# Two rows of x in tiles of their own, and a first down projection that waits bank by bank

### What is the reference?

```python
ALPHA = 2.0 ** 0.25                       # x: (8, 2048, 1024), per core (2048, 1024)
mixed = gate_a * (attn @ w_attn_br) + gate_b * (y_s @ w_ssm_br)
mix_out = mixed @ w_out                   # w_out: 1024 x 1024
h = layer_norm(ALPHA * x + mix_out, ln1_g, ln1_b)
ff = (silu(h @ w_ff_gate) * (h @ w_ff_up)) @ w_ff_down    # width 2816
x = layer_norm(ALPHA * h + ff, ln2_g, ln2_b)
```

### What was edited?

Rows 10 and 11 of x get the tiles `XK[0]` and `XK[1]`, placed where two gate-weight tiles lie whose last use is over by then. They are loaded in GpSimd's program at step 28 of the mixer's 32, instead of after the adds of rows 8 and 9; rows 12 and 13 take over the `XJ` tiles of rows 8 and 9, and are loaded when these have been added. Ahead of the first down projection TensorE waits for the copy out of bank 4 before its first half and for that out of bank 5 before its second, in place of all four copies; the wait for the 16 copies moves to the fourth quarter's start.

```diff
+    XK = [at("XK%d" % i, A0 + o, [128, D], F32) for i, o in enumerate((37376, 9216))]
...
+    d_xk = sems("d_xk", 2)
...
+    def x_rows(j):
+        if j in (10, 11):
+            return XK[j - 10], d_xk[j - 10], 16
+        return XJ[j % 2], d_xj[j % 2], 16 * (j // 2 + (1 if j < 10 else 0))
+
     def ln_stats(e, c):
         for i in range(4):
             j = 4 * c + i
+            xr, d_xr, landed = x_rows(j)
             for nh in range(2):
                 hsl = slice(nh * 512, (nh + 1) * 512)
                 e.wait_ge(p_wo, 2 * j + nh + 1)
                 if nh == 0:
-                    e.wait_ge(d_xj[j % 2], 16 * (j // 2 + 1))
+                    e.wait_ge(d_xr, landed)
                     if c:
                         e.wait_ge(a_hb, j - 3)
                         e.wait_ge(d_hs[i], 16 * c)
-                e.scalar_tensor_tensor(out=HT1[i][:, hsl], in0=XJ[j % 2][:, hsl], scalar=ALPHA, in1=PS[6 + nh],
+                e.scalar_tensor_tensor(out=HT1[i][:, hsl], in0=xr[:, hsl], scalar=ALPHA, in1=PS[6 + nh],
...
-            if qt != 2 and qt != 3:
+            if qt != 2:
                 e.wait_ge(v_ht, 4 * qt + 4)
...
             if qt == 0:
                 h_transpose(e, 3)
-                e.wait_ge(v_ht, 16)
...
                     if j:
                         e.wait_ge(v_res, 32 + 2 * (j - 1) + nh + 1)
+                    else:
+                        e.wait_ge(v_ht, 13 + nh)
...
     def load_x_rows(e, j):
-        if j >= 2:
+        if j in (10, 11):
+            e.wait_ge(p_gate, 2 * (16 + j) + 2)
+        elif j in (12, 13):
+            e.wait_ge(v_res, 2 * (j - 3))
+        elif j >= 2:
             e.wait_ge(v_res, 2 * (j - 1))
-        e.dma_start(out=XJ[j % 2][:], in_=x_tiles[j]).then_inc(d_xj[j % 2], 16)
+        xr, d_xr, _ = x_rows(j)
+        e.dma_start(out=xr[:], in_=x_tiles[j]).then_inc(d_xr, 16)
...
+                if n == 28:
+                    load_x_rows(e, 10)
+                    load_x_rows(e, 11)
             if tc:
-                for j in range(4 * tc - 2, 4 * tc + 2):
+                for j in range(12 if tc == 3 else 4 * tc - 2, 4 * tc + 2):
                     load_x_rows(e, j)
```

### What did one profiled run look like?

One profiled execution on the slowest core, in us unless ns is written; L12 is line 12 of the kernel. 1 busy time (PEld: TensorE's weight loads), 2 busy tenths in 40 slices (PEclk: granted clock), 3 DMA queues, 4 the chain that ended last, 5 costly groups with the idle time before them and its releaser, 6 DMA issues.

```text
span 1275.2 us, 20697 instructions; the slowest of 8 cores (1266.4 to 1275.2 us)
## 1 busy us (share of the span) xinstructions
PE 1163.5 (91%) x7496; PEld 601.9 (47%) x7496; DVE 695.1 (55%) x980; ACT 388.5 (30%) x516; POOL 318.7 (25%) x337
## 2 busy tenths in 40 slices
PE   4799889898999954799999997999999999999997
PEld 3564464556574633444444443444444444444443
DVE  5797957687857579723253635473531351153125
ACT  4462343344432334532225251432021111101110
POOL 4203644355554343021216161321000000000000
PEclk9899999999999955799999998999999999999999
DMA  9936989997859972796235327766274136316102
GB/s 156 179 119 149 123 152 117 132 150 91 100 84 125 120 228 96 196 229 232 99 99 215 116 99 241 253 217 213 83 228 152 67 107 235 121 66 227 37 17 83
DMA packets 49442, 183.48 MB, mean 144 GB/s; under 512 B 5728, under 2 KB 20832, under 8 KB 39904
## 3 DMA queue, kind: packets, MB, share of 16 engines
q1 hardware_dynamic: 36224, 120.78, 29.2%
q0 software_dynamic: 12544, 58.23, 28.9%
q10 hardware_dynamic: 576, 3.15, 0.6%
HBM read 192.68 MB, written 57.66 MB: 196 GB/s over the span
## 4 chain that ended last, share of the span: by engine, by line
PE 79%; DVE 9%; issue 4%; DMA 4%; ACT 3%; POOL 0%; DVEq 0%; ACTq 0%; POOLq 0%; SPq 0%
PE ps L1112 24%; PE ps L1132 12%; PE ps L814 9%; PE ps L1037 9%; PE ps L865 7%; PE ps L1079 4%; PE ps L832 3%; PE ps L920 2%; PE ps L1047 2%; PE ps L1052 2%; DVE BM L412 2%; PE ps L851 2%; DMA xin<-x 1%; PE ps L1022 1%; DMA WB<-w_qkv 1%
## 5 line engine op out<-in xcount | busy, mean ns | idle before, releaser
L1112 PE MATMUL ps<-xT,WF 128*128 128x512 bf16 x1408 | 304.7, 379 | 0.0
L1112 PEld LDWEIGHTS ps<-xT,WF 128*128 128x128 bf16 x1408 | 137.7, 98 | 165.7
L814 PE MATMUL ps<-xT,WB 128*128 128x512 bf16 x768 | 181.8, 383 | 10.8 <-DVE RC L347 5.2
L735 DVE TENSOR_TENSOR AT<-ps,SG 128x512 bf16<-128x512 f32 x88 | 60.8, 691 | 209.1 <-PE ps L1112 204.2
L1132 PE MATMUL ps<-Wdn,AT 128*128 128x512 bf16 x704 | 152.6, 379 | 1.8 <-DVE xT L653 1.8
L1436 POOL TENSOR_SCALAR_AFFINE_SELECT PB<-PB 128x512 bf16<-128x512 bf16 x150 | 102.5, 703 | 121.6 <-ACT PB L1176 121.6
L1176 ACT ACTIVATE PB<-ps 128x1024 bf16<-128x1024 f32 (+1 forms) x96 | 80.0, 834 | 143.1 <-PE ps L832 141.8
L1336 ACT ACTIVATE SG<-ps 128x512 f32<-128x512 f32 x88 | 52.5, 597 | 225.6 <-PE ps L1112 222.0
L1037 PE MATMUL ps<-xT,WG 128*128 128x512 bf16 x512 | 115.7, 379 | 0.0
L814 PEld LDWEIGHTS ps<-xT,WB 128*128 128x128 bf16 x768 | 71.1, 98 | 92.7 <-issue 21.7
L1132 PEld LDWEIGHTS ps<-Wdn,AT 128*128 128x128 bf16 x704 | 68.8, 98 | 84.8 <-issue 2.0
(11 more groups left out here) (156 smaller groups left out, 1339.5 us busy)
## 6 DMA issues: line engine op xcount, KB each, us to landing
WF<-ffb SPq DMA_DIRECT2D x44, 1024.0 KB, 9.2
WG<-gtb SPq DMA_DIRECT2D x24, 512.0 KB, 3.7
ffb<-w_ff POOLq DMA_DIRECT2D x11, 1024.0 KB, 45.5
XJ<-x POOLq DMA_DIRECT2D x16, 512.0 KB, 4.0
hscr<-HT POOLq DMA_DIRECT2D x16, 512.0 KB, 5.7
XJ<-hscr SPq DMA_DIRECT2D x16, 512.0 KB, 4.6
WB<-w_qkv POOLq DMA_DIRECT2D x5, 1536.0 KB, 15.6
out<-PRE SPq DMA_DIRECT2D x15, 512.0 KB, 2.6
```

The lines of the kernel that those rows point to most:

```text
L735: e.tensor_tensor(out=AT[:, f, :], in0=PS[1 + 2 * (f % 2)], in1=SG[:], op=ALU.mult).then_inc(v_at, 1)
L814: ins = e.matmul(PS[bank], lhsT=WB[it % 2][:, kt, off:off + 128], rhs=xT[:, kt, tc * 512:(tc + 1) * 512], start=(kt == 0), stop=(kt == NKT ...
L1112: ins = e.matmul(PS[2 * (f % 2) + which], lhsT=WF[kk % NWS][:, kt, which, (f % 2) * 128:(f % 2) * 128 + 128], rhs=xT[:, kt, qt * 512:(qt + ...
```

### How fast was the old version?

| What | Value |
|---|---|
| median of 3 executions | 1276.83 us (1274.83 to 1438.46) |
| the profiled execution | 1277.11 us; its slowest core, 2, spans 1275.2 us |
| spans of the eight cores | 1266.4 to 1275.2 us |
| TensorE busy, core 2 | 1163.5 us (91%) |
| loads of rows of x by GpSimd's queue, issue to landing | median 4.0 us |
| load of row 10 | issued at 771.85 us, 11.3 us to landing |
| load of row 11 | issued at 775.31 us, 11.3 us to landing |
| 766 to 772 us: granted clock, DMA share, GB/s | 1.00, 0.59, 168 |
| 772 to 778 us | 1.00, 1.01, 357 |
| 778 to 784 us (TensorE busy 0.00 us) | 0.82, 0.94, 330 |
| 784 to 790 us | 0.61, 0.55, 198 |

### Faster or slower?

The edit saved 0.83% of the run time.

| | kernel before | changed kernel |
|---|---|---|
| median | 1276.81 us | 1264.95 us |
| ratio, with 95% interval | | 0.9917 (0.9903 to 0.9932) |
| profiled execution, slowest core's span | 1275.2 us (core 2) | 1262.8 us (core 5) |
| spans of the eight cores | 1266.4 to 1275.2 us | 1254.3 to 1262.8 us |

The kernel is faster by 0.8%: 11.9 us by the medians, 8.7 to 12.4 us by the interval.

The account below looks back on a forecast made before the run. TensorE was taken to set the pace where the change acts; 8.8 - 0.5 + 1.7 = 10 us (0.8%) gave 1267 us, with 1262 to 1273 us in 8 of 10 cases.

Parts of the forecast that it names:

- The stall and the clock behind it: Third chunk's output projection: removing TensorE's 6.6 us wait and 2.2 us of matmuls at a lowered clock is worth 8.8 us.
- Why the load was late: Row 10's load was issued into the weight-load burst; at step 28, some 13 us earlier, it meets a quiet DMA.
- The give-back at the store of row 7: Row 11's add waits 0 to 1.5 us for this store, behind two more issues on GpSimd; 0.5 us taken.
- The down projection: Ahead of the first down projection, waiting for copies by halves removes some 1.7 of TensorE's 1.8 us wait.
- Gains reach the end: Behind the first down projection TensorE waits for nothing, so the gains, 10 us in all, reach the end.
- The way to a slower end: Feed-forward loads and row stores come 9 us closer to the weight burst; TensorE stalls 10 us, some 1279 us.

### Why was the prediction right, and where a step missed?

The main cause of the gain is one stall of TensorE that the early loads of rows 10 and 11 take away. In the kernel before, the load of row 10 was issued into four weight loads of 1 MB each and took 11.3 us; VectorE's add waited for it, and TensorE waited for VectorE. Without that stall, the slowest core gets from the start of the third chunk's output projection to the first feed-forward matmul in 16.12 us instead of 25.09, 8.97 us less. With the early loads alone the mean span of cores 0 to 3, on the chip of the experiments, fell from 1273.5 to 1262.7 us, and the stretch from that start to the end by 8.5 us of the 10.3 that the whole change saves there.

**The stall and the clock behind it, 8.8 us forecast: right.** Forecast were 6.6 us of idle time and 2.2 us of matmuls at a lower clock; 8.97 us were measured between the slowest cores, 8.5 in the mean of all eight. The idle time alone would have given too little. In the kernel before, TensorE's last matmul before the stall ended at 777.6 us and the next began at 784.19; single microseconds of that time (busy time of TensorE, granted clock, DMA share, GB/s):

```profile
780.00:781.00 1.00, 0.00 (x0) 1.00 0.81 246
...
782.00:783.00 1.00, 0.00 (x0) 0.50 1.02 418
...
787.00:788.00 1.00, 1.00 (x4) 0.50 0.91 340
...
789.00:790.00 1.00, 1.00 (x8) 1.00 0.00 0
```

The granted clock fell from 1.00 (2.4 GHz) to 0.50 (1.2 GHz) while TensorE was idle, and was still 0.50 up to 788 us, when it worked again; 16 matmuls that take 3.6 us took 5.82. After the change the clock stays at 1.00 through the same part, and the longest of these matmuls falls from 634 to 379 ns. The Trainium skill ("TensorE: Matmul & The Clock Gate", section "What's actually happening") gives 1.2 GHz as this clock's state for an idle array and 2.4 GHz as that for a busy one; the trace agrees, with 0.50 and 1.00.

**Why the load was late: right, and shown from both sides.** With the two new tiles but the loads at the old moment, row 10's load took 10.6 to 12.6 us on cores 0 to 3, TensorE stalled 5.9 to 8.0 us, and the mean span of cores 0 to 3 was 1272.3 us against 1273.5 of the kernel before, with the waits by bank included: more tiles alone gain nothing that can be seen. With the old tiles and the old moment but the four weight loads held back, row 10 landed in 3.5 to 4.1 us, the stall was gone, and the mean span of these cores was 1263.7 us. The Trainium skill ("DMA: Bandwidth & Descriptors", section "Issuing engines are not separate DMA queues") states that transfers started by different engines run on the same 16 DMA engines and interleave. The trace agrees: the row was loaded by GpSimd's queue and the weights by SyncE's, and with the DMA share at 1.01 the row took about three times as long.

**The give-back at the store of row 7, 0.5 us forecast: missed.** The step took the store, pushed back by the two new load issues on GpSimd, to land as much later as it was issued later, and so to delay row 11's add by up to 1.5 us. By its own figures the store would land 12.1 us after the third output projection's start and the add would come at 12.5, so the 0.5 was an allowance that the sum did not ask for. The store was issued later, 1.01 us after that start (766.20 - 765.19) instead of 0.04, took 10.0 us instead of 11.0, and landed 11.0 us after the start on the slowest cores of both kernels. Over the eight cores of the changed kernel it landed 9.9 to 12.4 us after the start. Row 11's add began later than forecast, 13.3 us after the start on every core (778.52 on the slowest), because VectorE was busy with the rows before until then, and it waited for no store. Nothing was given back.

**The down projection, 1.7 us forecast: right.** From the start of the last transposes to the first down matmul it is 1.99 us instead of 3.79, 1.80 less. With the waits by bank alone the same distance is 1.98 us on core 1 and no wait appears in the later halves; that run's time is too scattered to show 1.8 us by itself. The traces of two other kernels show it: from the third output projection's start to the end, the changed kernel takes 497.6 to 497.8 us on its eight cores, and with the early loads but the old wait cores 0 to 3 take 499.3 to 499.4, in the mean 1.75 us more.

**Gains reach the end: right.** The feed-forward from there on takes 387.41 us against 387.38, with no new wait. The two terms make 10.8 us of the 11.9 between the medians. The slowest core of the one profiled execution gained 12.4; 1.67 us of that lie ahead of the third output projection, in a part that scatters by over 8 us from core to core in both kernels. From that projection on, the mean of the eight cores gained 10.3 us, against a forecast of 10; the measured 1264.95 us lies 2 us below the 1267 forecast, and most of that is not shown to be the change's work. Inside the 10.3, two small errors met: the 0.5 us that were not given back, and a stall that cost 8.5 us in the mean of the cores, less than on core 2, from which it was read.

**The way to a slower end**, a stall because loads and stores come nearer to the weight burst, didn't happen in the changed kernel. That a late load can do this is shown by the run with the held-back burst: on two of cores 0 to 3 the weight loads behind the burst met row 14's load, which took 6.7 and 6.9 us, and TensorE had a new stall of 2.0 and 2.2 us.

### What carries over to other kernels?

A small load that is issued only when its buffer comes free can fall into a burst of large prefetches and then take longer, here 11.3 us instead of 3.5 to 4.1; look at what the DMA carries at that moment, and give the small load an earlier moment (a dead buffer elsewhere is enough) or hold the burst back. More buffers that didn't move the issue gained nothing here. When a stall of a few microseconds is taken off TensorE, count the matmuls behind it at the lower clock too: here they were a quarter of what the stall cost, 2.2 of 8.8 us.

### What did the runs show of the hardware that was not expected?

- The price of the lower clock isn't fixed by the length of the stall. Over the eight cores of the kernel before, stalls of 5.55 to 6.72 us were followed by 16 matmuls of 4.97 to 6.39 us, against 3.6 at full clock; a stall of 6.42 us had the cheapest (4.97), one of 5.55 us had 5.68. Even the stalls of 2.0 and 2.2 us in the run with the held-back burst were followed by 5.30 us. There the clock was still at 1.00 when TensorE went on: on core 3 it was idle until 828.73 us, and the granted clock was 1.00 up to 829 us, 0.50 from 829.5 to 832.5 and 1.00 again from 833.
- The store of row 7, issued 0.66 us behind the burst's first load before the change and 1.64 us behind it after, took 10.0 to 11.2 us on the eight cores before and 8.9 to 11.4 after. Issuing it a microsecond later into the burst shows no fixed price.
- Outside the burst, the row loads at step 28 took 5.0 to 7.5 us over the eight cores when issued one right behind the other, against 3.5 to 4.1 us for a single row with the burst held back.
